# One more probability buffer and a lag of two key blocks in global attention

## What was changed

There is a third buffer for the exponentials' output, with a counter of its own, and PV trails the scores by two key blocks and no longer by one, in global attention. Room for it comes from the scratch of the rotary step, tA and tB, which now lie in oT, the tile that takes attention outputs out of PSUM, and bear its name for the scheduler. In the K/V stage, the scaling of a token block by its norm goes from VectorE to GpSimd.

```diff
@@ buffers @@
-        tA = sb("tA", [128, 256])
-        tB = sb("tB", [128, 256])
...
         oT = sb("oT", [128, 512])
+        tA = oT[:, 0:256]
+        tB = oT[:, 256:512]
+        pT2 = sb("pT2", [128, 2, 512], BF16)
...
+        pT.append(pT2[:])
...
-        cnt = dict(xt=0, st=0, oa=0)
+        cnt = dict(xt=0, st=0, oa=0, pt=0)
@@ rope_ops @@
-            sc.add("dve", I("tensor_tensor", out=tAv, in0=x1, in1=C, op=ALU.mult), [inname, rname], ["tA"])
-            sc.add("dve", I("tensor_tensor", out=tBv, in0=x2, in1=Sn, op=ALU.mult), [inname, rname], ["tB"])
-            sc.add("dve", I("tensor_tensor", out=out_ap_fn(0), in0=tAv, in1=tBv, op=ALU.subtract), ["tA", "tB"], [outname])
-            sc.add("dve", I("tensor_tensor", out=tAv, in0=x2, in1=C, op=ALU.mult), [inname, rname], ["tA"])
-            sc.add("dve", I("tensor_tensor", out=tBv, in0=x1, in1=Sn, op=ALU.mult), [inname, rname], ["tB"])
-            sc.add("dve", I("tensor_tensor", out=out_ap_fn(1), in0=tAv, in1=tBv, op=ALU.add), ["tA", "tB"], [outname])
+            sc.add("dve", I("tensor_tensor", out=tAv, in0=x1, in1=C, op=ALU.mult), [inname, rname], ["oT"])
+            sc.add("dve", I("tensor_tensor", out=tBv, in0=x2, in1=Sn, op=ALU.mult), [inname, rname], ["oT"])
+            sc.add("dve", I("tensor_tensor", out=out_ap_fn(0), in0=tAv, in1=tBv, op=ALU.subtract), ["oT"], [outname])
+            sc.add("dve", I("tensor_tensor", out=tAv, in0=x2, in1=C, op=ALU.mult), [inname, rname], ["oT"])
+            sc.add("dve", I("tensor_tensor", out=tBv, in0=x1, in1=Sn, op=ALU.mult), [inname, rname], ["oT"])
+            sc.add("dve", I("tensor_tensor", out=out_ap_fn(1), in0=tAv, in1=tBv, op=ALU.add), ["oT"], [outname])
 
         def kv_gen(src_rows, rope_rows, kcol, gidx, KTt, Vt, idx, ktname, vname, s):
             X, XS, HT, KR, SQ, KN, KN2, KRR, RP = (f"xtK{s}", f"xsK{s}", f"hTK{s}", f"krawK{s}", f"sqkK{s}", f"knK{s}",
@@ -322,7 +324,7 @@
             yield
             rstd_ops(ssxK[s][:], rsxK[s][:], D, f"ssxK{s}", f"rsxK{s}")
             yield
-            sc.add("dve", I("tensor_scalar", out=xsK[s], in0=xtK[s], scalar1=rsxK[s][:, 0:1], scalar2=None, op0=ALU.mult),
+            sc.add("pool", I("tensor_scalar", out=xsK[s], in0=xtK[s], scalar1=rsxK[s][:, 0:1], scalar2=None, op0=ALU.mult),
                    [X, f"rsxK{s}"], [XS])
             yield
             for c in range(DC):
@@ -563,29 +565,32 @@
             it = 0
             for j in range(4):
                 obs = (0, 1)
-                pend = None
+                pend = []
+
+                def pv(pkb, pslot):
+                    for two in range(2):
+                        sc.add("pe", I("matmul", oacc[obs[two]][0:65, 0:Tq], lhsT=Vaug[:, pkb, two, :], rhs=pT[pslot][:, two, 0:Tq],
+                                       start=(pkb == 0), stop=(pkb == nkb - 1)), ["Vaug", f"pT{pslot}"], [OA[obs[two]]])
+
                 for kb in range(nkb):
                     slot = cnt["st"] % 2
                     cnt["st"] += 1
+                    pslot = cnt["pt"] % 3
+                    cnt["pt"] += 1
                     for two in range(2):
                         r0 = two * 64
                         sc.add("pe", I("matmul", st_slot[slot][:, two, 0:Tq], lhsT=KT[r0:r0 + 64, kb * 128:(kb + 1) * 128],
                                        rhs=QaT[qslot][r0:r0 + 64, j, 0:Tq], start=True, stop=True), ["KT", f"QaT{qslot}"], ST[slot])
-                    sc.add("act", I("activation", out=pT[slot][:, :, 0:Tq], in_=st_slot[slot][:, :, 0:Tq], func=AF.Exp),
-                           ST[slot], [f"pT{slot}"])
-                    if pend is not None:
-                        pkb, pslot = pend
-                        for two in range(2):
-                            sc.add("pe", I("matmul", oacc[obs[two]][0:65, 0:Tq], lhsT=Vaug[:, pkb, two, :], rhs=pT[pslot][:, two, 0:Tq],
-                                           start=(pkb == 0), stop=(pkb == nkb - 1)), ["Vaug", f"pT{pslot}"], [OA[obs[two]]])
-                    pend = (kb, slot)
+                    sc.add("act", I("activation", out=pT[pslot][:, :, 0:Tq], in_=st_slot[slot][:, :, 0:Tq], func=AF.Exp),
+                           ST[slot], [f"pT{pslot}"])
+                    pend.append((kb, pslot))
+                    if len(pend) > 2:
+                        pv(*pend.pop(0))
                     it += 1
                     if it % bgstep == 0 and os.environ.get("K_BG", "1") == "1":
                         next(bg, None)
-                pkb, pslot = pend
-                for two in range(2):
-                    sc.add("pe", I("matmul", oacc[obs[two]][0:65, 0:Tq], lhsT=Vaug[:, pkb, two, :], rhs=pT[pslot][:, two, 0:Tq],
-                                   start=(pkb == 0), stop=(pkb == nkb - 1)), ["Vaug", f"pT{pslot}"], [OA[obs[two]]])
+                while pend:
+                    pv(*pend.pop(0))
                 for two in range(2):
                     evac_O(obs[two], nb, two * 4 + j, ya, "ya", False)
             for _ in bg:
```

## What the kernel has to compute

```python
def global_attention(q, k, v):       # 8 query heads, 2 KV heads, head size 64
    def one_block(qi):
        s = einsum('bqkgd,bskd->bkgqs', qi, k).astype(float32)
        p = softmax(s, axis=-1)
        return einsum('bkgqs,bskd->bqkgd', p, v)

def encoder_layer(x, ...):           # x: (2, 16384, 1024), and again (2, 8192, 1024)
    h = rmsnorm(x, norm_mix_g)
    proj = h @ w_in                  # qa | ka | va | qb | kb | vb, width 1536
    qa = apply_axial_rope(rmsnorm(qa, ...)); ka = apply_axial_rope(rmsnorm(ka, ...))
    ya = global_attention(qa, ka, va)
    yb = window_attention(rmsnorm(qb, ...), rmsnorm(kb, ...), vb, sink_b, slopes)
    x = x + concatenate([rmsnorm(ya), rmsnorm(yb)], -1) @ w_out
    u = depthwise_conv_centred(rmsnorm(x) @ w_up, conv_w, conv_b)
    gate, up = u[..., :2816], u[..., 2816:]
    return x + (gelu(gate) * up) @ w_down
```

## Baseline

| | |
|---|---|
| time, median of 2 runs | 11368.48 us (11317.54 to 11419.42) |
| profiled execution | 11392.67 us |
| its span, slowest core (core 2) | 11391.1 us; other cores from 11238.8 us |
| PE busy | 8721.0 us, 77% |
| ACT busy | 7217.0 us, 63% |
| DVE busy | 3272.5 us, 29% |
| POOL busy | 487.8 us, 4% |
| score matmuls (64x512) | 11776, two for each head pair and key block |
| PV matmuls (128x512 to 65 rows) | 11776; PE idle before them 1188.1 us, 1130.1 us of it for ACT |
| exponentials and other ACT work from PSUM into the arena | 6344, busy 5735.7 us; ACT idle before them 2246.1 us, 2219.6 us of it for PE |

### One profiled run, no edit

The page is one execution under the profiler, slowest core; times in us unless marked ns, Lnnn a source line. Parts: engine busy times, 40 slices in busy tenths (PEclk is TensorE's granted clock), DMA queues, the critical chain, the costliest instruction groups (busy, mean ns, idle before and its releaser), DMA issues. The chain is left out here.

```text
span 11391.1 us, 148520 instructions; the slowest of 8 cores (11238.8 to 11391.1 us)
## 1 busy us (share of the span) xinstructions
PE 8721.0 (77%) x45560; PEld 3591.8 (32%) x45560; DVE 3272.5 (29%) x7440; ACT 7217.0 (63%) x10258; POOL 487.8 (4%) x662
## 2 busy tenths in 40 slices
PE   4658888788888878888788785578878748788788
PEld 3432222222222222222222324222222225555555
DVE  6851011110110101111110007312111126666667
ACT  4537867778677786777778655376666633333344
POOL 1110000000000000000000001100000000000000
PEclk7679989899898999989899877798788857777889
DMA  5420000000000000000000004000000040000000
GB/s 147 139 87 5 4 12 12 1 20 5 16 9 4 16 5 18 7 10 14 1 19 1 8 12 147 31 6 23 18 6 19 12 136 23 31 23 23 31 23 27
DMA packets 121247, 327.19 MB, mean 29 GB/s; under 512 B 45552, under 2 KB 46064, under 8 KB 120480
## 3 DMA queue, kind: packets, MB, share of 16 engines
q1 hardware_dynamic: 120480, 317.70, 8.5%
HBM read 265.11 MB, written 52.54 MB: 28 GB/s over the span
## 5 line engine op out<-in xcount | busy, mean ns | idle before, releaser
L106 ACT ACTIVATE sA_arena<-psA 128x1024 bf16<-128x1024 f32 (+3 forms) x6344 | 5735.7, 938 | 2246.1 <-PE psA L106 2219.6
L106 PE MATMUL psA<-sA_arena,sA_Vaug 128*65 128x512 bf16 (+1 forms) x11776 | 3482.0, 378 | 1188.1 <-ACT sA_arena L106 1130.1
L106 PE MATMUL psA<-sA_arena,sA_KT 64*128 64x512 bf16 (+1 forms) x11776 | 2288.6, 387 | 0.0
L106 PEld LDWEIGHTS psA<-sA_arena,sA_Vaug 128*65 128x65 bf16 x11776 | 847.6, 111 | 2744.0 <-issue 2716.4
L106 PEld LDWEIGHTS psA<-sA_arena,sA_KT 64*128 64x128 bf16 x11776 | 565.6, 93 | 2288.9 <-issue 2265.3
L106 PE MATMUL psB<-sB_h2T,sB_w_up_s 128*128 128x258 bf16 x8448 | 1180.9, 301 | 19.6 <-DVE sB_h2T L106 19.6
L106 PEld LDWEIGHTS psB<-sB_h2T,sB_w_up_s 128*128 128x128 bf16 x8448 | 903.0, 107 | 326.1 <-issue 111.5
L106 DVE COPY sA_oT<-psA 65x512 f32<-65x512 f32 (+1 forms) x224 | 144.7, 646 | 2936.0 <-PE psA L106 2936.0
L106 ACT ACTIVATE sB_t1g<-psB,sB_convc 128x256 f32<-128x256 f32 x528 | 297.4, 563 | 838.6 <-PE psB L106 838.3
L106 PE MATMUL psA<-sA_identb,sA_arena 128*128 128x128 bf16 x3064 | 348.3, 258 | 511.5 <-DVE sA_arena L106 355.9
L106 PE MATMUL psB<-sB_w_down_s,sB_aT 128*128 128x512 bf16 x2112 | 605.6, 414 | 46.4 <-DVE sB_aT L106 44.8
(11 more groups left out here) (94 smaller groups left out, 5139.8 us busy)
## 6 DMA issues: line engine op xcount, KB each, us to landing
sA_arena<-xseqP SPq DMA_DIRECT2D x76, 512.0 KB, 3.8
sA_xt<-xseqP SPq DMA_DIRECT2D x52, 512.0 KB, 3.7
sA_xt<-xextP SPq DMA_DIRECT2D x48, 512.0 KB, 3.5
sB_stg<-w_up SPq DMA_DIRECT2D x32, 704.0 KB, 7.1
sA_arena<-xseqS SPq DMA_DIRECT2D x38, 512.0 KB, 3.5
x1P<-sA_x1t SPq DMA_DIRECT2D x34, 514.0 KB, 3.5
sA_x1t<-xextP SPq DMA_DIRECT2D x34, 512.0 KB, 3.5
sB_x1s<-x1P SPq DMA_DIRECT2D x32, 514.0 KB, 5.2
```

Source lines behind the costliest of these rows:

```text
L106: inst = getattr(eng, name)(*args, **kw)
```

## A guess before measuring

The prediction took ScalarE, idling behind TensorE, to bound global attention, and VectorE the K/V stage. It summed 11368 - 660 (attention) - 20 (K/V stages) = 10690 us, range 10430 to 11080.

## Timing with the edit

The edit saved 8.9% of the run time.

The changed kernel takes 0.911 of the time of the kernel before (95% interval 0.905 to 0.916); its median is 10588.7 us (10402.9 to 10976.7, 11 runs), against 11431.0 us (11317.5 to 11478.7, 10 runs). In part of the runs of either kernel the cores of one die, or of both, stand at a lower granted clock and take longer; the medians include such runs, the ratio doesn't, and the three runs of the changed kernel without it took 10402.9 to 10406.6 us.

What follows compares the result with a forecast made beforehand.

Steps and rivals of the forecast that it cites:

- the starting point: Time of the whole kernel before the change, 11368 us, from which the prediction subtracted its gains.
- ScalarE needs 0.97 us a block: Global attention: two exponentials take 1.94 us, so ScalarE's own bound is 0.97 us per key block, against 1.12 before.
- Three quarters of 883 us stays: Global attention: at most 5888 blocks x 0.15 = 883 us goes; three quarters kept, an estimated gain of 660 us.
- ScalarE was busy only 159 of 200 us: Ends of head pairs and threaded projections: figure given, at clock 0.98, for TensorE being full there anyway.
- ScalarE is the next bound, TensorE just under it: Global attention after the change: ScalarE bounds at 0.97 us a block; TensorE needs about 0.39 + 0.52 = 0.91 us.
- 20 us gained in the K/V stages: K/V stage, both sequences, 248 blocks: moving the 749 ns scaling to GpSimd frees VectorE, 20 us gained despite added waits.
- two extra waits a block: K/V stage: the shared rope scratch adds two waits per block, some 0.15 us each as an estimate.
- the way to the other side: Attention: TensorE at clock 0.81 needs 1.12 us a block, gain gone; K/V 50 us slower: 11420 us; no separate chance.

## Review

### Why the forecast had the right cause and was too small

The forecast said 680 us less (6%), 10690 us; it was 862 us on core 6, and 8.9% in the comparison of runs. The main cause is the one named: with a lag of two blocks and a third buffer, the scores of block k+2 no longer stand behind a PV that waits for the exponential of block k, and ScalarE's gap of 0.30 us in every two blocks closes. Attention fell by 1069 us on core 6, from 6005 to 5125 us in P, the longer sequence, and from 2063 to 1874 us in S. Three runs show that this is the order of the work together with the buffer: the changed kernel with the lag put back to one needed 6004 us for attention of P, with the lag of two but only two buffers (the exponential placed last, so that the result stays the same) 5981, and the kernel before with nothing but the shared scratch 6008.

What failed is the sizing of two terms, and they failed in opposite directions. Attention was put at 660 us and gave 1069. The K/V stages were put at 20 us gained and lost 211. Had the second term been right, the forecast would have been 413 us short and not 182; that it came this near is partly luck. A further 113 us of its distance from core 6's 10394 us lie in the starting point, 11368 us, a time set by cores at the lower clock, where core 6 took 11256.

Step by step:

- "ScalarE needs 0.97 us a block" was mis-sized. It was read as 1.94 us of two merged exponentials, halved. But one lasts 1.02 us, so the second started 1.94 - 1.02 = 0.92 us after the first: neighbours overlap by about 0.10 us. A gapless stream therefore runs at 0.92, and 0.91 to 0.92 was measured. The steady gain is 1.12 - 0.915 = 0.205 us a block, not 0.15. The Trainium skill, "ScalarE: Activation LUTs", section "What ACT_TABLE_LOAD costs", says that back-to-back ACTIVATEs overlap by about 93 ns. The pair behind a gap agrees, with 0.10 us; in the gapless stream of the changed kernel the recorded rows are longer and overlap by 0.17 to 0.23 us, while the starts stay 0.91 us apart.
- The two parts of the gain can be counted on core 6. Idle time before the full-width exponentials of attention fell from 1330 to 394 + 213 us, and before the half-width ones from 226 to 96 + 42 us: 811 us. The half of the 5120 full-width exponentials that used to start after a gap now start within the tail of the one before: 2560 x 0.10 = 256 us. Together 1067 us, of 1069 measured. ScalarE's totals over the two attention stages say the same, with overlaps counted once: its busy time fell from 5784 to 5531 us, by 253, and its idle time from 2284 to 1468 us, by 816. Here are the rows of the count, from 900 to 9300 us, first before, then changed:

```profile
L106 ACT ACTIVATE sA_arena<-psA 128x1024 bf16<-128x1024 f32 x5106 | 5006.2, 1021 | 1330.3 <-PE psA L106 1300.6 <-ACT sA_arena L106 8.4 <-issue 0.3
L106 ACT ACTIVATE sA_arena<-psA 128x512 bf16<-128x512 f32 x768 | 448.1, 597 | 226.0 <-PE psA L106 222.2 <-ACT sA_arena L106 0.9
```

```profile
L106 ACT ACTIVATE sA_arena<-psA 128x1024 bf16<-128x1024 f32 x3414 | 3422.3, 1074 | 394.2 <-PE psA L106 390.6 <-ACT sA_arena L106 0.3
L106 ACT ACTIVATE sA_pT<-psA 128x1024 bf16<-128x1024 f32 x1706 | 1832.0, 1074 | 212.5 <-PE psA L106 210.8
L106 ACT ACTIVATE sA_arena<-psA 128x512 bf16<-128x512 f32 x512 | 302.1, 597 | 95.8 <-PE psA L106 90.4 <-ACT sA_arena L106 0.7 <-ACT sA_pT L106 0.5
L106 ACT ACTIVATE sA_pT<-psA 128x512 bf16<-128x512 f32 x256 | 152.9, 597 | 42.3 <-PE psA L106 39.2 <-ACT sA_arena L106 1.1
```

- "Three quarters of 883 us stays", 660 us, was mis-sized too: of the idle time, 811 us went, 92% of 883. It held back a quarter because TensorE would be full at the ends of head pairs and around the threaded projections, and gave as a sign that ScalarE was busy only 159 of 200 us. But 0.30 us in every 2.24 is 27 us of those 41 idle ones: most of the sign was the very gap that closes. ScalarE still waits around the head pairs and projections (some 745 us in all by the rows above), but most of that was in the time before as well. So of the 409 us that attention gave beyond its term, 151 are this share and 256 the overlap.
- "ScalarE is the next bound, TensorE just under it" was right. Without a quarter of the exponential's columns a block fell from 0.915 to 0.87 us, and no further, with the matmuls following one another without a wait: that is TensorE's own time for four matmuls of 512 columns, 0.04 us under ScalarE's. The forecast had put it at 0.91.
- "20 us gained in the K/V stages" had the wrong sign: they lost 135 and 76 us. No sum stood behind the 20. With the scaling put back on VectorE core 6 took 10238 us, 156 less than in the changed kernel, so three quarters of that loss is the move to GpSimd: 2842 ns for 128x1024 f32 to bf16, against 749 ns. The forecast thought of "over twice as long" on GpSimd, but took no account of its load. In each block GpSimd does its two other operations (about 0.4 and 0.45 us), stands some 0.9 us until the scaling's input is there, and scales for 2.84 us; that adds up to the 4.6 us that a block now takes, where it took 4.04. GpSimd was busy 153 of 200 us and VectorE, which had been busy 164, only 126.
- The rest of the loss, 32 and 22 us, is the shared scratch; alone in the kernel before it lengthened the stages by 31 and 24 us. Its two extra waits a block were foreseen, at 0.15 us each, an estimate without a row. It was near: 55 us over the 192 token blocks that go through the rotary step is 0.29 us a block.
- A lower clock under the denser stream, the way to the other side, didn't come in attention of P: 0.97 after, 0.98 before. In S it was 0.81 to 0.82 in one stretch of either kernel, and attention still fell by 189 us.

So the kernel could have had 1069 us and kept all but the scratch's 55: with the scaling on VectorE, core 6 took 1018 us less than before.

### What to carry to other kernels

In a loop over several in-order engines, write down what stands behind what: a consumer that waits for a result should be issued after the producer's next piece of work, and the lag then needs its own buffer; here the buffer alone was worth 1 us in attention of the longer sequence and the lag alone 24, of 6005, and both together 880, or 1069 us with the shorter sequence. Take an engine's floor from the spacing of the starts in its gapless stretches, not from merged busy time divided by the count. Before work is moved to a less busy engine, add its duration there, from a row of that engine, to what the engine does per iteration, and compare the sum with the period.

### What the runs showed of the hardware that was not expected

- The 128x1024 scaling by a value per partition, with one tensor as input, took 2842 ns on GpSimd (2842 to 2882 over all 248 of core 6), longer than its product of two 128x1024 f32 tensors in the same kernel, 1892 ns. The Trainium skill, "GPSIMD Engine Reference", section "4.1 Engine selection", calls elementwise operations of one input roughly line-rate there, in its row on add, multiply and maximum; the measurement differs, with 3.8 times VectorE's 749 ns.
- In the slower K/V stage TensorE is nearly always at its lower level, 1.2 GHz: over 200 us of the K/V stage of S the granted clock was 0.69 before and 0.52 after. Eight matmuls of 256 columns took 1.86 us after; before, sets of 1.03 and of 1.86 us alternate. How much of the 211 us is due to that was not separated; with the scaling back on VectorE the clock was 0.72 there.
- The granted clock in the record is not to be trusted early in the run: over 200 to 400 us it says 1.00 and over 400 to 600 us 0.65 on core 6 of the changed kernel, while TensorE's busy time is nearly the same (135.1 and 133.6 us). Four matmuls of 256 columns took 1.06 us in either stretch, and eight took 1.86 us near 400 us on core 1, where the record says 1.00, as long as in the stretch at 0.52.
